# A decoder step on one Trainium2 core: the set-up of the prompt's recurrences moved into the last column chunk of the projection to z

## The chip, the cores and the metric

The kernel runs on one core of a Trainium2 chip, as one launch. The metric is device time in microseconds (us); less is better. The core has five engines that each work through a program of their own, in order, and meet at semaphores: TensorE (PE in the profile), VectorE (DVE), ScalarE (ACT), GpSimd (POOL) and SyncE (SP), which here only issues DMAs.

## The reference

One step of a two-layer decoder trunk, for a prompt of 1024 rows and 8 sample rows. In each layer a normalised input is multiplied by one wide weight matrix, and the columns of the product z feed four kinds of heads:

```python
h = _rmsnorm(x, prm['norm_pre_mix'][l])
z = h @ prm['w_in'][l]                       # 1024 x 3740
(rq, rk, rv, rg, mq, mk, mv, mi, mf, mo, gqkv, ga, gbeta, gg, nq, nkv, ngate) = jnp.split(z, IN_SPLITS, axis=-1)
o_ret, ret_S = _retention(_rope(heads(rq), pos), _rope(heads(rk), pos) * scale, heads(rv), ...)
o_ml, ml_C, ml_n, ml_m = _mlstm(heads(mq), heads(mk) * scale, heads(mv), mi + b_i, mf + b_f, ...)
gconv, gdn_conv = _causal_dwconv(st['gdn_conv'], gqkv, prm['gdn_conv_w'][l])
gq, gk, gv = jnp.split(jax.nn.silu(gconv), 3, axis=-1)
decay = -jnp.exp(gdn_A_log) * jax.nn.softplus(ga + dt_bias)
o_g, gdn_S = _gated_delta(_l2norm(heads(gq)) * scale, _l2norm(heads(gk)), heads(gv), decay, sigmoid(gbeta), ...)
```

Retention, mLSTM and gated DeltaNet are recurrences over blocks of the prompt. Before the first block they need quantities of all blocks: log forget gates and log decays, their running sums within a block, running maxima, and the chain of the mLSTM's shift m from block to block. All of these come from 16 columns of z (mi, mf, ga, gbeta) and some parameters. That is the set-up that is moved here. Two feed-forward and projection stages follow in each layer and aren't touched.

## The kernel before, in words

A layer is a chain of stages, and at the end of each all engines meet and its semaphores are cleared (`kit.clear`). The first two matter here.

**Stage 1, `project_in` (from L427).** z is made in 8 chunks of 468 columns (464 in the last), in the order `CHUNKS = (4, 5, 6, 0, 1, 2, 3, 7)` (L434). A chunk has 9 tiles of rows: eight of the prompt (t = 0 to 7) and one with the sample rows (t = 8). Tiles are numbered n = 9 i + t, so n = 0 to 71. A tile is 24 matmuls (16 for t = 8) into bank n % 8 of PSUM (L565 to L570): the product is made of high and low parts of both operands. ACT copies tiles t = 0, 2, 4, 6 out of PSUM (L608) and DVE tiles t = 1, 3, 5, 7, 8 (L659, L656 and L657); SP stores them to DRAM (L538).

The weights of the next chunk are split while a chunk is computed. After its work on tile t, ACT makes the high part of row block t (L600) and DVE the low part (L646). PE waits for `lo_ready` before it uses each of the eight blocks, in the first tile of the next chunk.

The depthwise convolution over gqkv runs beside this, for the 8 row tiles j of the prompt, at tile numbers written out by hand:

```python
conv_in = {29 + 5 * j: j for j in range(NT)}      # L435: SP loads the four taps (L518)
conv_act = {33 + 5 * j: j for j in range(NT)}     # ACT and DVE: silu, squares
conv_scale = {34 + 5 * j: j for j in range(NT)}   # DVE: l2 norm
```

At `conv_in[n]` SP first waits until tile n is out of PSUM and, for j > 0, for `x_silu` of j - 1 (there is one buffer, `zs`). POOL multiplies the four taps (L580) and adds in pairs (L581, L582). In DVE's program the waits and work of `conv_act` (L665 to L672) stand behind the copy of tile n and ahead of the low part of row block t:

```python
dve.wait_ge(S("conved"), j + 1)
link(V.tensor_tensor(zs[:, 0], zs[:, 0], zs[:, 2], ALU.add), S("taps_added"))
dve.wait_ge(S("x_tanh"), j + 1)
link(V.scalar_tensor_tensor(x, x, 1.0, zs[:, 0], ALU.add, ALU.mult), S("x_silu"))
```

**Stage 2, `recurrent_prompt` (from L2246).** SP loads the gates' parameters and columns (`gates_in`), the heads of block 0 (`heads_in(0)`) and nine tables (`tables_in`), then values and heads of blocks 0 and 1, then sends decays and maxima as rows through DRAM (L1547, L1507). Then come 85 small loads for the sample rows (`data.load`, handed in as `beside`), and behind them `heads_in(2)`. DVE (L1943 to L1998), ACT and PE (L1616 to L1627) do the set-up, each step waiting for another engine's. Then the loop over blocks begins, with t = -1, which only prepares block 0: rope (L2138 to L2159), the masked decays from the rows (L2161, L2165), and L2198, the first use of both scores and decays.

Of the kernel before, what the change touches and what calls it, by code (L numbers as in the profile page):

```python
# [112 lines left out]
def program(nc, io):  # L113
    with ExitStack() as ctx:
# [33 lines left out]
        for l in range(DEPTH):  # L148
            with ExitStack() as c:
                h_hi = sb(c, "h_hi", [P, KD, ROWS], F32R)  # L150
                h_lo = sb(c, "h_lo", [P, KD, ROWS], F32R)
                project_in(kit, env, io, l, h_hi, h_lo)
            kit.next_stage()
            if io.get("mixers", True):
                mixers(kit, env, io, l)
# [271 lines left out]
def project_in(kit, env, io, l, h_hi, h_lo):  # L427
# [22 lines left out]
    A_TILES, V_TILES = (0, 2, 4, 6), (1, 3, 5, 7, SAMPLE)  # L450

# [8 lines left out]
    with ExitStack() as c:  # L460
# [5 lines left out]
        raw = sb("zi_raw", [P, 3 * PART, ZC])  # L466
        w_hi = sb("zi_whi", [P, 2, KD, ZC], F32R)
        w_lo = sb("zi_wlo", [P, 2, KD, ZC], F32R)
# [4 lines left out]
        low_z = sb("zi_low", [NB, ZC])  # L473
        zs = h[:].rearrange("p a k n -> p (a k n)").rearrange("p (j n) -> p j n", n=768)
# [7 lines left out]
        with nc.Block(no_gpsimd_drain=True) as b:  # L482
            @b.sync
            def _(sp):
# [39 lines left out]
                for i in range(NZ):  # L524
                    for t in range(TT):
# [26 lines left out]
            def _(pe):  # L552
                for i in range(NZ):
                    for t in range(TT):
# [3 lines left out]
                        if n >= NBK:  # L558
                            z_wait(pe, n - NBK)
                        for k in range(KD):  # L560
# [3 lines left out]
                            out, c0 = ps[:, n % NBK, 0:span(i)], slice(0, span(i))  # L564
                            nc.tensor.matmul(out, rows_hi, w_hi[:, i % 2, k, c0], start=(k == 0), stop=False)  # L565
                            if t == SAMPLE:
                                m = nc.tensor.matmul(out, rows_hi, w_lo[:, i % 2, k, c0], start=False, stop=(k == KD - 1))
                                continue
                            nc.tensor.matmul(out, rows_hi, w_lo[:, i % 2, k, c0], start=False, stop=False)  # L569
                            m = nc.tensor.matmul(out, rows_lo, w_hi[:, i % 2, k, c0], start=False, stop=(k == KD - 1))  # L570
                        m.then_inc(S("z_summed"), 1)

# [14 lines left out]
            def _(act):  # L587
                def h_high(t):
# [3 lines left out]
                def high(i, k):  # L592
# [7 lines left out]
                    A.activation(w_hi[:, i % 2, k, 0:span(i)], raw[:, part(i, k), 0:span(i)], ACT.Copy).then_inc(S("hi_ready"), 1)  # L600

                def chunk(i, t):
                    n = i * TT + t
                    if t in A_TILES:
# [3 lines left out]
                        A.activation(zo[:, n % NZO, 0:span(i)], ps[:, n % NBK, 0:span(i)], ACT.Copy).then_inc(S("z_by_act"), 1)  # L608
                    if n in conv_act:
# [22 lines left out]
            def _(dve):  # L632
# [11 lines left out]
                def low(i, k):  # L644
                    dve.wait_ge(S("hi_ready"), KD * i + k + 1)
                    V.tensor_tensor(w_lo[:, i % 2, k, 0:span(i)], raw[:, part(i, k), 0:span(i)], w_hi[:, i % 2, k, 0:span(i)].bitcast(F32),  # L646
                                    ALU.subtract).then_inc(S("lo_ready"), 1)

                def chunk(i, t):
                    n = i * TT + t  # L650
                    if t in V_TILES:
# [21 lines left out]
                    if n in conv_scale:  # L673
# [5 lines left out]
                        link(V.tensor_tensor(qk, qk, bc(ss8[:, 1], 8, [P, 8, HD]), ALU.mult), S("x_scaled"))  # L679
                    if t < KD and i + 1 < NZ:  # L680
# [2941 lines left out]
```

## Time and profile before

| what | value |
| --- | --- |
| time, median of 3 runs | 4123.53 us (4115.71 to 4125.43) |
| the profiled execution: its own time | 4113.04 us |
| the profiled execution: its span | 4111.3 us |
| PE busy | 3677.8 us, 89% of the span |
| DVE, ACT, POOL busy | 1908.6, 1260.1, 411.4 us |

The span is what the profiler saw of the program from its first to its last instruction. The stages follow one another, so a stage that gets shorter makes the program shorter by as much, whatever the mean load of its engines is. Each stage comes twice, once for each layer; the rows below are of the first layer, unless a time above 2000 us shows that they are of the second.

### The profile page before, as it was taken

The page shows a single profiled execution, that of the slowest core. Times are in us where ns is not written, and L with a number is a line of the kernel's source. Part 1 is how long each engine was busy: PE and PEld are TensorE (multiplying, and loading weights), DVE is VectorE, ACT ScalarE, POOL GpSimd, SP SyncE. Part 2 cuts the span into 40 slices and gives each one's busy share as a digit, 9 for nine tenths or more (in the row PEclk, how much of TensorE's full clock was granted, in tenths as well). Part 3 has the DMA queues.
Part 4 walks back from the last instruction along what each step waited for, and adds up shares of the span by engine and source line. Part 5 has one row for each costly group of instructions (what it writes and reads, how often), then busy time and mean ns, then how long its engine had stood idle before and what let it go on. Part 6 is the DMA issues. An engine that isn't in the chain of part 4 may idle for free. (4 is left out here: it accounts for less than half of the span.)

```text
span 4111.3 us, 55178 instructions
## 1 busy us (share of the span) xinstructions
PE 3677.8 (89%) x22004; PEld 3151.8 (77%) x22004; DVE 1908.6 (46%) x3752; ACT 1260.1 (31%) x2863; POOL 411.4 (10%) x287
## 2 busy tenths in 40 slices
PE   5999697698979999999979996967798999999998
PEld 3888587446668999997768885854465799999875
DVE  3234487663444333335541336875533543333345
ACT  2111265452222212124331113645422321121333
POOL 0035101002100000000000550010021100000000
PEclk9999799798989999999989997978898999999999
DMA  7344332306332222255542433332252422222653
GB/s 241 130 145 148 100 110 83 103 7 221 161 123 90 65 75 64 76 189 192 199 156 92 165 129 110 99 96 58 90 213 94 152 64 78 62 78 62 231 180 134
DMA packets 304475, 499.98 MB, mean 122 GB/s; under 512 B 66757, under 2 KB 228325, under 8 KB 299632
## 3 DMA queue, kind: packets, MB, share of 16 engines
q1 hardware_dynamic: 298955, 421.21, 32.1%
q0 software_dynamic: 4608, 67.11, 4.0%
q10 hardware_dynamic: 656, 8.13, 0.6%
q8 instruction: 175, 2.87, 0.3%
q14 instruction: 81, 0.66, 0.1%
HBM read 395.16 MB, written 116.52 MB: 124 GB/s over the span
## 5 line engine op out<-in xcount | busy, mean ns | idle before, releaser
L1042 PE MATMUL ps<-h_hi,fu_hi 128*128 128x344 f32 x2112 | 682.3, 323 | 10.1 <-DVE h_lo L1266 7.3
L1044 PE MATMUL ps<-h_hi,fu_lo 128*128 128x344 f32 x2112 | 677.5, 321 | 0.0
L1043 PE MATMUL ps<-h_lo,fu_hi 128*128 128x344 f32 x2112 | 677.1, 321 | 0.0
L565 PE MATMUL ps<-zi_whi,h_hi 128*128 128x468 f32 (+1 forms) x1152 | 433.4, 376 | 49.6 <-DVE zi_wlo L646 49.6
L1042 PEld LDWEIGHTS ps<-h_hi,fu_hi 128*128 128x128 f32 x2112 | 398.1, 188 | 14.1 <-DVE h_lo L1266 7.8
L1044 PEld LDWEIGHTS ps<-h_hi,fu_lo 128*128 128x128 f32 x2112 | 398.8, 189 | 0.0
L1043 PEld LDWEIGHTS ps<-h_lo,fu_hi 128*128 128x128 f32 x2112 | 398.2, 189 | 0.0
L569 PE MATMUL ps<-zi_wlo,h_hi 128*128 128x468 f32 (+1 forms) x1024 | 384.5, 375 | 0.0
L570 PE MATMUL ps<-zi_whi,h_lo 128*128 128x468 f32 (+1 forms) x1024 | 384.1, 375 | 0.0
L1068 PE MATMUL ps<-fd_whi,fd_fhi 128*128 128x512 f32 x704 | 276.6, 393 | 15.0 <-DVE fd_flo L1283 14.2
L565 PEld LDWEIGHTS ps<-zi_whi,h_hi 128*128 128x128 f32 x1152 | 217.6, 189 | 79.2 <-DVE h_lo L642 50.8
L1070 PE MATMUL ps<-fd_whi,fd_flo 128*128 128x512 f32 x704 | 275.3, 391 | 0.0
L1069 PE MATMUL ps<-fd_wlo,fd_fhi 128*128 128x512 f32 x704 | 274.6, 390 | 0.0
L570 PEld LDWEIGHTS ps<-zi_whi,h_lo 128*128 128x128 f32 x1024 | 193.4, 189 | 25.4
L569 PEld LDWEIGHTS ps<-zi_wlo,h_hi 128*128 128x128 f32 x1024 | 193.6, 189 | 24.7
L1277 DVE TENSOR_TENSOR fd_wlo<-w_ahead,fd_whi 128x1024 fp32r<-128x1024 f32 x88 | 107.7, 1224 | 176.8 <-ACT fd_whi L1131 176.8
L1356 DVE TENSOR_TENSOR fu_f<-fu_c,ps 128x344 f32<-128x344 f32 x132 | 67.2, 512 | 239.6 <-PE ps L1044 187.2
L608 ACT ACTIVATE zi_z<-ps 128x468 f32<-128x468 f32 (+1 forms) x64 | 35.7, 559 | 450.6 <-PE ps L570 450.6
L646 DVE TENSOR_TENSOR zi_wlo<-zi_raw,zi_whi 128x468 fp32r<-128x468 f32 (+1 forms) x128 | 96.9, 764 | 165.0 <-ACT zi_whi L600 163.9
L1344 DVE TENSOR_SCALAR fu_c<-fu_g,fu_side 128x1024 f32<-128x1024 f32 x44 | 33.1, 753 | 301.2 <-ACT fu_g L1176 301.1
L1068 PEld LDWEIGHTS ps<-fd_whi,fd_fhi 128*128 128x128 f32 x704 | 132.6, 188 | 51.0 <-DVE fd_wlo L1277 18.6
L580 POOL TENSOR_TENSOR zi_h<-zi_h,zi_cw 128x768 f32<-128x768 f32 x64 | 123.0, 1922 | 464.6 <-DMA zi_h<-z 460.9
(624 smaller groups left out, 6736.4 us busy)
## 6 DMA issues: line engine op xcount, KB each, us to landing
w_ahead<-w_ffn_down SPq DMA_DIRECT2D x44, 1024.0 KB, 5.5
z<-zi_z SPq DMA_DIRECT2D x112, 234.0 KB
zi_h<-z SPq DMA_DIRECT2D x64, 384.0 KB, 4.6
f_all<-fu_f SPq DMA_DIRECT2D x44, 516.0 KB, 3.3
w_ahead<-w_ffn_gate SPq DMA_DIRECT2D x44, 512.0 KB, 4.8
w_ahead<-w_ffn_up SPq DMA_DIRECT2D x44, 512.0 KB, 6.1
fd_raw<-w_ffn_down SPq DMA_DIRECT2D x22, 1024.0 KB, 5.7
zi_raw<-w_in SPq DMA_DIRECT2D x24, 936.0 KB, 5.5
```

The costliest lines, as they stand in the source:

```text
L565: nc.tensor.matmul(out, rows_hi, w_hi[:, i % 2, k, c0], start=(k == 0), stop=False)
L569: nc.tensor.matmul(out, rows_hi, w_lo[:, i % 2, k, c0], start=False, stop=False)
L570: m = nc.tensor.matmul(out, rows_lo, w_hi[:, i % 2, k, c0], start=False, stop=(k == KD - 1))
L580: link(G_.tensor_tensor(zs[:, k], zs[:, k], cw[:, k, :], ALU.mult))
L646: V.tensor_tensor(w_lo[:, i % 2, k, 0:span(i)], raw[:, part(i, k), 0:span(i)], w_hi[:, i % 2, k, 0:span(i)].bitcast(F32), ALU.subtract).th ...
L1042: nc.tensor.matmul(out, up_hi[f % 2][:, j, k, :], h_hi[:, k, seg], start=(k == 0), stop=False)
L1043: nc.tensor.matmul(out, up_hi[f % 2][:, j, k, :], h_lo[:, k, seg], start=False, stop=False)
L1044: m = nc.tensor.matmul(out, up_lo[f % 2][:, j, k, :], h_hi[:, k, seg], start=False, stop=(k == KD - 1))
L1068: nc.tensor.matmul(out, hi, w_hi[:, q, part], start=(f == 0), stop=False)
L1069: nc.tensor.matmul(out, hi, w_lo[:, q, part], start=False, stop=False)
L1070: m = nc.tensor.matmul(out, lo, w_hi[:, q, part], start=False, stop=(f == NF - 1))
L1277: V.tensor_tensor(w_lo[:, q], raw(pp)[:, f % 2], w_hi[:, q].bitcast(F32), ALU.subtract).then_inc(S("w_low"), 1)
```

## The change

The set-up leaves `recurrent_prompt` and goes into `project_in`, between the tiles of the last chunk (n = 63 to 71, `FINAL` = 63). Its tiles get fixed places at the top of SBUF, over the buffers of the weights, which are free once the last weights are split. The last chunk uses six PSUM banks, and the set-up the other two. The convolution is moved forward: its tiles come every 4 tiles of z and no longer every 5, so that it is done before the last chunk.

```diff
-    conv_in = {29 + 5 * j: j for j in range(NT)}
-    conv_act = {33 + 5 * j: j for j in range(NT)}
-    conv_scale = {34 + 5 * j: j for j in range(NT)}
+    conv_in = {29 + 4 * j: j for j in range(NT)}
+    conv_act = {32 + 4 * j: j for j in range(NT)}
+    conv_scale = {33 + 4 * j: j for j in range(NT)}
+    FINAL = (NZ - 1) * TT
+    def bank(n):
+        return n % NBK if n < FINAL else (n - FINAL) % 6
...
             @b.sync
+                        if n == FINAL - 1:
+                            sp.wait_ge(S("lo_ready"), KD * NZ)
+                            setup.tables(sp)
+                            for k in range(NZO):
+                                sp.wait_ge(S(f"z_stored{k}"), 16 * len(range(k, FINAL, NZO)))
+                            setup.gate_columns(sp)
+                            sp.wait_ge(S("x_stored0"), 16)
+                            sp.wait_ge(S("z_summed"), FINAL)
+                            setup.first_heads(sp)
+                        if n == FINAL + 5:
+                            setup.rows_out(sp, 0)
+                        if n == FINAL + 6:
+                            setup.rows_back(sp, 0)
+                        if n == FINAL + 7:
+                            setup.rows_out(sp, 1)
+                setup.rows_back(sp, 1)
+                setup.all_in(sp)
...
             @b.tensor
+                        if n == FINAL + 2:
+                            z_wait(pe, users[6][-1])
+                            setup.pe_sums(pe)
+                        if n == FINAL + 3:
+                            z_wait(pe, users[7][-1])
+                            setup.pe_rows(pe)
+                        if n == FINAL + 4:
+                            setup.pe_max(pe)
+                        if n == FINAL + 5:
+                            setup.pe_ends(pe)
+                        if n == FINAL + 7:
+                            setup.pe_mu(pe)
...
             @b.scalar
+                    if n == FINAL + 1:
+                        setup.act_gates(act, link)
+                    if n == FINAL + 3:
+                        setup.act_decays(act, link)
+                    if n == FINAL + 5:
+                        setup.act_shifts(act, link)
...
             @b.vector
+                    if n == FINAL + 1:
+                        setup.dve_gates(dve, link)
+                    if n == FINAL + 2:
+                        setup.dve_decays(dve, link)
+                    if n == FINAL + 3:
+                        setup.dve_scan(dve, link)
+                    if n == FINAL + 4:
+                        setup.dve_max(dve, link)
+                        setup.dve_shifts(dve, link)
+                    if n == FINAL + 7:
+                        setup.dve_rows(dve, link)
...
+    def pe_sums(self, pe):
+        S, T, R, ps = self.kit.sem, self.kit.nc.tensor, self.R, self.env["ps"]
+        pe.wait_ge(S("lf_g"), 1)
+        T.matmul(ps[:, 6, 0:64], R.upper[:], R.qa[:, LF:G + 1].rearrange("p a t h -> p (a t h)"), start=True, stop=True)
+        T.matmul(ps[:, 6, 64:96], R.ones[:], R.qa[:, G].rearrange("p t h -> p (t h)"), start=True, stop=True).then_inc(S("sums"), 1)
...
+    def dve_gates(self, dve, link):
...
+        dve.wait_ge(S("gates_in"), self.ldg.n)
+        dve.wait_ge(S("tables_in"), self.ldc.n)
+        link(V.memset(R.ones[:], 1.0))
+        link(V.memset(R.scan[:], -3.0e38))
+        link(V.memset(R.mp[:, 0], 0.0))
...
 def prompt_sync(kit, env, io, l, R, sp, beside, zk, zq):
...
-    heads_in(0)
...
     values_in(0)
     heads_in(1)
     values_in(1)
-    for k, ready in enumerate(("decay_rows", "max_rows")):
-        sp.wait_ge(S(ready), 1)
-        sp.dma_start(env["r_rows"][k].rearrange("t (h n) -> (t h) n", h=H), R.rows[:, k]).then_inc(S("rows_stored"), 16)
-    sp.wait_ge(S("rows_stored"), 32)
-    rows_in(0)
-    rows_in(1)
     beside(Loads(sp, env["kept"]))
...
     link(V.tensor_copy(R.mprev[:], R.mp[:, NT]))
-    link(V.tensor_scalar(R.gains[:, 0:3:2], R.gains[:, 0:3:2], 0.5, None, ALU.mult))
     link(V.tensor_copy(R.gain[:, :, 1, :], R.gains[:, 1, :].unsqueeze(1).to_broadcast([P, 2, 256])))
...
     dve.wait_ge(S("cleared"), 1)
```

The new methods of `PromptSetup` hold the moved lines. `tables` issues 13 loads (`c_upper`, four gate vectors, `c_xi`, `c_last`, `c_maskT`, `c_lev`, `c_levT`, `c_rope`, three gains), `gate_columns` two (8 columns of z each, all 1024 rows), and `first_heads` three, which were `heads_in(0)`. `dve_gates` goes on with the 12 operations of L1950 to L1962, of which the eleventh signals `lf_g`. The 19 loads at the head of `prompt_sync` are gone; on DVE its part of the stage keeps two copies and the wait for the cleared states ahead of its loop.

DVE's program before, around the last low parts for chunk 6 (the rows with `zi_wlo`; the last of them belongs to tile n = 52, the row with `zi_low` is tile 53, and the rows with `zi_h` and `zi_xc` are the convolution's `conv_act`):

```order
L659 COPY zi_z<-ps 128x468
L646 TENSOR_TENSOR zi_wlo<-zi_raw,zi_whi 128x468 x2
L659 COPY zi_z<-ps 128x468
L646 TENSOR_TENSOR zi_wlo<-zi_raw,zi_whi 128x468
L656 COPY zi_low<-ps 8x468
L657 TENSOR_TENSOR zi_z<-ps,zi_low 8x468
L665 TENSOR_TENSOR zi_h<-zi_h 128x768
L667 SCALAR_TENSOR_TENSOR zi_xc<-zi_xc,zi_h 128x768
```

The same place in DVE's program of the change:

```order
L709 COPY zi_z<-ps 128x468
L696 TENSOR_TENSOR zi_wlo_0_483<-zi_raw_481,zi_whi_0_482 128x468 x2
L709 COPY zi_z<-ps 128x468
L715 TENSOR_TENSOR zi_h<-zi_h 128x768
L717 SCALAR_TENSOR_TENSOR zi_xc<-zi_xc,zi_h 128x768
L718 TENSOR_TENSOR zi_sq<-zi_xc 128x512
L721 TENSOR_REDUCE zi_ss_489<-zi_sq 128x8
L722 TENSOR_SCALAR zi_ss_489<-zi_ss_489 128x8
L696 TENSOR_TENSOR zi_wlo_0_483<-zi_raw_481,zi_whi_0_482 128x468
L706 COPY zi_low<-ps 8x468
```

The last low part for chunk 6 stood ahead of a `conv_act`, and now stands behind one (that of j = 5).

SP's program before, from the last stores of z (L538) over the end of stage 1 (the branches) into stage 2:

```order
L538 DMA z<-zi_z 128x464 x4
L538 DMA z<-zi_z 8x464
L522 DMA g_conv<-zi_xc 128x768
L482 UNCONDITIONAL_BRANCH
L2252 UNCONDITIONAL_BRANCH
L80 DMA r_gates<-mlstm_b_i 128x4
L80 DMA r_gates<-mlstm_b_f 128x4
L80 DMA r_gates<-gdn_dt_bias 128x4
L80 DMA r_gates<-gdn_A_log 128x4
L80 DMA r_zsm<-z 128x8x8 x2
L80 DMA r_upper<-c_upper 128x128
```

SP's program of the change, from the last of the 13 table loads to the end of stage 1 (`r_zsm` are the gate columns, L1604 sends rows out, L1611 brings them back):

```order
L80 DMA r_gains_462<-gdn_norm 128x256
L80 DMA r_zsm_464<-z 128x8x8 x2
L80 DMA r_xq_475<-g_conv 128x512
L80 DMA r_zq_474<-z 128x512 x2
L550 DMA z<-zi_z 128x464
L534 DMA g_conv<-zi_xc 128x768
L550 DMA z<-zi_z 128x464 x5
L1604 DMA r_rows<-r_rows_472 32x128
L550 DMA z<-zi_z 128x464
L1611 DMA r_brow_473<-r_rows 128x512 x2
L550 DMA z<-zi_z 128x464
L1604 DMA r_rows<-r_rows_472 32x128
```

The loads of the set-up stand ahead of all nine stores of the last chunk, the gate columns behind the tables, and the second trip of rows stands among the last stores.

## Rows read from the trace of the kernel before

**Rows 1.** Stretches: us, busy us of each engine, granted clock, DMA share, GB/s.

```profile
92.00:448.00 356.00, 355.06 (x1664) 314.01 (x1664) 119.87 (x175) 62.30 (x109) 107.45 (x56) 1.00 0.41 140
448.00:475.00 27.00, 3.08 (x12) 2.15 (x13) 12.54 (x62) 3.62 (x6) 1.75 (x5) 0.56 0.68 184
```

**Rows 2.** Timeline of DVE, set-up and first block: start, us, instruction, idle before and releaser.

```profile
452.44 0.17 DVE L1943 MEMSET r_ones<- 128x128 f32 x1 [3.93 <-PEq L110]
458.05 0.19 DVE L1950 TENSOR_TENSOR r_qa<-r_zsm,r_gates 128x32 f32<-128x32 f32 x1 [4.81 <-DMA r_upper<-c_upper]
461.74 0.19 DVE L1961 SCALAR_TENSOR_TENSOR r_qa<-r_qa,r_gates 128x32 f32<-128x32 f32 x1
...
476.90 0.69 DVE L2138 TENSOR_TENSOR r_ta<-r_zq,r_rope 128x512 f32<-128x512 f32 x1
...
483.63 0.69 DVE L2161 TENSOR_TENSOR r_w<-r_brow,r_maskT 128x512 f32<-128x512 f32 x1 [3.93 <-DMA r_brow<-r_rows]
...
486.49 0.69 DVE L2198 TENSOR_TENSOR r_NLT<-ps,r_w 128x512 f32<-128x512 f32 x1 [0.98 <-ACT r_w L1895]
```

**Rows 3.** Timeline of POOL in stage 1.

```profile
249.71 7.93 POOL L580 TENSOR_TENSOR zi_h<-zi_h,zi_cw 128x768 f32<-128x768 f32 x4 [202.99 <-DMA zi_h<-z]
...
266.51 2.04 POOL L584 TENSOR_TENSOR zi_ss<-zi_ss,mhalf 128x8 f32<-128x8 f32 x1 [4.74 <-DVE zi_ss L672]
275.40 7.90 POOL L580 TENSOR_TENSOR zi_h<-zi_h,zi_cw 128x768 f32<-128x768 f32 x4 [6.84 <-DMA zi_h<-z]
...
422.38 7.61 POOL L580 TENSOR_TENSOR zi_h<-zi_h,zi_cw 128x768 f32<-128x768 f32 x4 [6.34 <-DMA zi_h<-z]
...
432.00 1.84 POOL L582 TENSOR_TENSOR zi_h<-zi_h 128x768 f32<-128x768 f32 x1
```

**Rows 4.** Timeline of DVE around the first `conv_act`.

```profile
261.81 0.96 DVE L665 TENSOR_TENSOR zi_h<-zi_h 128x768 f32<-128x768 f32 x1 [1.74 <-POOL zi_h L582]
...
263.75 0.96 DVE L667 SCALAR_TENSOR_TENSOR zi_xc<-zi_xc,zi_h 128x768 f32<-128x768 f32 x1 [0.99 <-ACT zi_xc L614]
...
266.40 0.65 DVE L646 TENSOR_TENSOR zi_wlo<-zi_raw,zi_whi 128x468 fp32r<-128x468 f32 x1
```

**Rows 5.** Timeline of DVE: the copies of tiles 62 and 71 out of PSUM.

```profile
403.22 0.64 DVE L656 COPY zi_low<-ps 8x468 f32<-8x468 f32 x1 [1.04 <-PE ps L567]
...
447.22 0.63 DVE L656 COPY zi_low<-ps 8x464 f32<-8x464 f32 x1 [2.70 <-PE ps L567]
```

**Rows 6.** Timeline of SP's queue: when each DMA was issued, and how long issuing took.

```profile
268.48 1.88 SPq L518 DMA_DIRECT2D zi_h<-z  x4
...
454.15 1.06 SPq L80 DMA_DIRECT2D r_zsm<-z  x2
455.25 1.25 SPq L80 DMA_DIRECT2D r_upper<-c_upper  x1
...
457.96 0.43 SPq L80 DMA_DIRECT2D r_rope<-c_rope  x1
...
463.04 0.43 SPq L80 DMA_DIRECT2D r_vr<-z  x1
...
478.29 1.76 SPq L1507 DMA_DIRECT2D r_brow<-r_rows  x4
...
513.47 0.33 SPq L80 DMA_DIRECT2D r_xq<-g_conv  x1
```

**Rows 7.** Timeline of PE: the first use of the heads of block 2.

```profile
521.13 0.60 PE L1602 MATMUL ps<-ident,r_xq 128*128 128x128 f32 x4
```

**Rows 8.** DMAs issued from 448 to 475 us: count, size, median us to landing.

```profile
r_zsm<-z SPq DMA_DIRECT2D x2, 32.0 KB, 3.1
```

**Rows 9.** DMAs issued from 510 to 530 us, in the same columns.

```profile
r_zq<-z SPq DMA_DIRECT2D x4, 256.0 KB, 6.8
```

**Rows 10.** Stretches where stage 1 of layer 2 starts, as in Rows 1.

```profile
2111.00:2114.00 3.00, 3.00 (x9) 2.56 (x9) 2.38 (x4) 2.58 (x4) 0.00 (x0) 0.56 1.03 402
2114.00:2117.00 3.00, 3.00 (x16) 2.66 (x15) 2.71 (x3) 1.91 (x3) 0.00 (x0) 1.00 0.62 220
```

More of the change, by code:

```diff
@@ L450, in project_in @@
     A_TILES, V_TILES = (0, 2, 4, 6), (1, 3, 5, 7, SAMPLE)
+    def bank(n):
+        return n % NBK if n < FINAL else (n - FINAL) % 6
+    users = [[n for n in range(NZ * TT) if bank(n) == k] for k in range(NBK)]
     def z_wait(eng, n):
@@ L557, in _ @@
                             pe.wait_ge(S("h_low"), t + 1)
[L558 to L559 removed]
+                        before = [u for u in users[bank(n)] if u < n]
+                        if before:
+                            z_wait(pe, before[-1])
                         for k in range(KD):
@@ L1450, in __init__, with sb @@
         self.fq, self.fk = sb("fq", NT, H), sb("fk", NT, H)
-        def nc_t(name, shape, dt):
-            return nc.sbuf_tensor(name, shape, dt, allow_name_mangling=True)
-        self.scan = ctx.enter_context(nc_t("r_scan", [32, 2, 64 + P], F32))
-        self.rows = ctx.enter_context(nc_t("r_rows", [32, 2, P], F32))
-        self.brow = sb("brow", 2, 2, H, P)
+        self.scan = at("r_scan", [32, 2, 64 + P])
+        self.rows = at("r_rows", [32, 2, P])
+        assert at.at <= self.start + RAW_BYTES
+        at = Place(nc, self.start + RAW_BYTES, l)
+        self.brow, self.zq, self.xq = at("r_brow", [P, 2, 2, H, P]), at("r_zq", [P, 2, 4, 256]), at("r_xq", [P, 2, 8, HD])
+        assert at.at <= TOP
+class PromptTiles:
+    def __init__(self, nc, ctx, states, E):
+        def sb(name, *shape):
+            return ctx.enter_context(nc.sbuf_tensor("r_" + name, [P, *shape], F32, allow_name_mangling=True))
+        self.upper, self.maskT, self.last, self.ones, self.lev, self.lev0T, self.xi = E.upper, E.maskT, E.last, E.ones, E.lev, E.lev0T, E.xi
+        self.rope, self.gains, self.gates, self.zsm, self.qa, self.ends, self.mp, self.ml = E.rope, E.gains, E.gates, E.zsm, E.qa, E.ends, E.mp, E.ml
+        self.fq, self.fk, self.scan, self.rows, self.brow, self.zq, self.xq = E.fq, E.fk, E.scan, E.rows, E.brow, E.zq, E.xq
+        self.Sret, self.Caug, self.Sgdn, self.mprev = states.Sret, states.Caug, states.Sgdn, states.mprev
+        self.vr, self.vm, self.gz = sb("vr", 2, 256), sb("vm", 2, H, HD + 1), sb("gz", 2, 3, 256)
         self.ta, self.tb, self.qk = sb("ta", 8, HD), sb("tb", 8, HD), sb("qk", 2, 8, HD)
@@ L1986, in prompt_vector @@
-    for t in range(NT):
-        link(V.tensor_tensor(R.ml[:, t], R.ends[:, 0, t], R.mp[:, t], ALU.max))
-        link(V.tensor_tensor(R.mp[:, t + 1], R.ml[:, t], R.ends[:, 1, t], ALU.add))
-    link(V.tensor_tensor(qa[:, MU], qa[:, MXM], R.mp[:, 0:NT], ALU.max), S("mu"))
-    link(V.tensor_tensor(qa[:, GIN], R.mp[:, 0:NT], qa[:, MU], ALU.subtract))
-    link(V.tensor_tensor(qa[:, WEND], qa[:, CROW], R.ml[:], ALU.subtract))
-    link(V.tensor_tensor(qa[:, GEND], R.mp[:, 0:NT], R.ml[:], ALU.subtract))
```

300 lines of the change are left out of this document (181 added, 119 removed).

## The prediction

> **What bounds the kernel now.** I read the stretches first, since the change touches two stages only. In stage 1 PE is busy 355.1 of 356 us at full clock: nothing but matmuls sets its length, and DVE (120 us), ACT (62) and POOL (107) look idle enough to take more [rows 1]. In the 27 us behind it PE is busy 3.1 us, at about half the clock: this is the set-up, a chain of small steps from engine to engine, and nothing covers it [rows 1]. The timeline of DVE gives its length: stage 2 begins at 452.44, the gates wait for their loads until 458.05, rope of block 0 starts at 476.90, the rows from DRAM release L2161 at 483.63, and the first use of scores and decays together is at 486.49, 34.05 us into the stage [rows 2]. That is what the change can win. But the timelines of POOL and SP show that stage 1 has a second chain, which the busy times hide: the rounds of the convolution. All steps below are for one layer, in the clock of layer 1.
>
> **Cost 1: the convolution comes every 4 tiles.** A round goes: SP issues four loads, POOL starts 6.9 us later (268.48 to 275.40) [rows 3, 6]; POOL multiplies and adds, and DVE follows 12.1 us after POOL's start (249.71 to 261.81) [rows 3, 4]; DVE's add, ACT's tanh and DVE's silu take 2.9 us (261.81 to 263.75 + 0.96) [rows 4]. Only then may SP issue the next loads, for there is one buffer. So a round lasts 21.9 us at least. Tiles 62 and 71 leave PE 44.0 us apart, one chunk of 8 x 24 + 16 = 208 matmuls [rows 5]: 5.08 us for a tile, 3.4 for a sample tile. Five tiles are 23.7 to 25.4 us and hold a round. Four are 18.6 to 20.3 us and don't.
>
> The lateness adds up, and DVE carries it. Its waits stand ahead of low parts in its program. The first loads don't move, so the first round still ends (silu) at 264.7. SP adds 0.4 us, and where the tile that it must see copied is one of DVE's (37, 41, 57), DVE first does squares (1.7 us, 264.7 to 266.40 [rows 4]), a low part and the copy (0.65 each): 3.4 us in all. With 19.0 us from issue to "conved" and 2.9 to silu, the rounds end:
> j = 1 (issued 265.1) at 287.0; j = 2 (290.4) at 312.3; j = 3 (315.7) at 337.6; j = 4 (338.0) at 359.9; j = 5 (360.3) at 382.2.
> Round 5 stands at tile 52, ahead of the last low part for chunk 6, which is then done at 382.2 + 1.7 + 0.65 = 384.6. PE ends tile 53 at 403.2 - 44.0 = 359.2 [rows 5] and gets through seven blocks by 363.6. It stalls for 21.1 us.
> Then PE ends chunk 6 at 424.3. Round 6 is issued at 386.3 and ends at 408.2. Round 7 is issued at 411.6 and ends at 433.5. It stands at tile 60: squares to 435.2, low part to 435.9, a copy, POOL's power (2.04 us [rows 3]) and the scaling to 438.2, the last low part of all at 438.9. PE needed it at 428.7: a second stall, 10.3 us. Together 31.4.
>
> **Cost 2: the gates, and the set-up's own work.** SP's loads for the set-up stand behind the store of tile 62, which DVE copies behind that last low part: 440.6. The 13 tables take 8.1 us to issue (1.25 for `c_upper`, 1.7 for the gate vectors from 452.4 to 454.15, 5.1 for the rest from 457.96 to 463.04) [rows 2, 6], the gate columns 0.5 to the second, and 3.1 to land [rows 8]: 452.3. DVE's fills are 0.8 us, and from the first addition to the end of L1961 are 3.9 us [rows 2]: `lf_g` comes at 457.0. PE is through with tile 65 at 449.8 and stands at `pe_sums`: 7.2 us. Behind PE are the tiles 66 to 71, so nothing covers it. The set-up's ten matmuls and transposes are at most 3.1 us, at half the clock [rows 1]; I take 2.5. After such a stop PE restarts slowly: 9 matmuls in 3 us at a granted 0.56, then 16 at 1.00 [rows 10]; I take 2.0 us, once. Behind the two stalls of cost 1 the same loss is hidden, as DVE is later still. ACT's and DVE's steps in tiles 66 to 70 are covered by 5 us of matmuls each.
>
> **Cost 3: the end of the stage.** Before, 5.2 us pass from tile 71 in PSUM (447.22) to stage 2 (452.44) [rows 2, 5]. Now the maxima go out behind tile 70: 1.2 us for transpose and copy, 0.4 for SP, some 3.1 for the store (no row for it alone; the nearest [rows 8]), and 5.3 for the way back (478.29 to 483.63) [rows 2, 6]: 10.0 us, 6.6 behind tile 71, and about 1 for the meeting of the engines: 7.6. That is 2.4 more. Between nothing and 4 more is possible.
>
> Stage 1 so ends 31.4 + 7.2 + 2.5 + 2.0 + 2.4 = 45.5 us later.
>
> **The gain.** Stage 2 has left: POOL's clearing, 1.75 us [rows 1]; rope, 2.8 (476.90 to 483.63 less the wait of 3.93) [rows 2]; from L2161 to L2198 2.9 us, or 0.5 more as PE's scores now follow rope directly. So L2198 comes after 7.9 us and not 34.05: 26.2 gained. It doesn't all stay. `heads_in(2)` was issued 61.0 us into the stage and used at 68.7 (513.47, 521.13) [rows 6, 7]. What stands ahead of it on SP's queue loses only the set-up: 1.75, 15 loads of 0.5, and 33.4 for the sample's loads (480.05 to 513.47) [rows 6] leave it at 42.6. It is now wanted at 68.7 - 26.2 = 42.5. The last of its loads is issued 0.8 later, and lands 6.8 after that [rows 9], as it is queued behind the sample's states: 7.7 us. The shortest landing that I have, 3.1, would give 4.0. I take 7: PE stands there with all of its program behind it. The gain is 19 us.
>
> **Sum.** 45.5 - 19 = 26.5 us worse a layer, 53 in both. On the profiled execution that is 4113.0 + 53 = 4166. The median of the runs shown is 10.5 above that execution, and on it the sum is 4176.5.
>
> **A rule on POOL and DVE, weighed.** The four multiplications took 7.93 and 7.90 us while DVE had splits and copies, and 7.61 in the last chunk, where it had none; from 422.38 to 433.84 the whole of POOL's part took 11.5, not 12.1 [rows 3]. With DVE standing still in each round, rounds may be 0.6 us shorter: seven of them make 4.5 us a layer, and the time 4167.5. The Trainium skill (SBUF — State Buffer, section "Who interferes with whom") says that a DVE instruction with two inputs in SBUF and a GpSimd instruction that reads SBUF exclude one another for their whole length. By that rule POOL's part would always be the short one here. The rows agree in sign, not by a whole instruction. I leave the sum, and lower the range.
>
> **Rivals.**
> 1. The convolution keeps up. If a round fitted into 20.3 us, cost 1 would be gone. SP would come to the tables at 404.9, `lf_g` would come at 421.3 against tile 65 at 418.5: 2.8 us; with 2.5 and 2.4 that is 7.7, less 19: 11.3 faster a layer, 4101. For it: POOL's times are rough. Against it: POOL's start and DVE's release 12.1 us later are other engines' events too, and the sum 6.9 + 12.1 + 2.9 must lose 1.6 us and more. 7%.
> 2. Everything is covered, heads too: 26.2 a layer, 4071. It needs rival 1 and no wait for gates. 2%.
> 3. Rounds of about 20 us: the stalls of cost 1 shrink to some 8 to 14 us, and cancel the gain: 4112 to 4136, no change. 4%.
> 4. Rounds grow. The four loads are 1.5 MB, and where the weights of the next chunk are in flight they land later; at 1.5 us more a round the last low part comes 10 us later: 4197. 8%.
> 5. The forecast: the two stalls, the wait for gates, the shorter stage 2. 79%.
>
> **Numbers.** The low end takes the short POOL part (-4.5), loads that land 0.6 sooner (6.34 of idle on POOL before the last round [rows 3]; -4), heads that land fast (-3) and no longer tail (-2): 13 a layer, 27 in both, 4150. The high end takes 0.5 us more a round (+3.5), tables that land behind the gate columns (+1), and the full wait for heads (+1): 32 a layer, 4188. With the spread of the runs of before (4115.7 to 4125.4) I say 4147 to 4193. This range leaves out rivals 1 to 3 and a good part of rival 4. A measurement of this kernel tells a change from none at about 0.3%, 12 us. Faster: rivals 1 and 2, 9%. Same: 4%. Slower: 87%.
>
> **What the profile after would show.** Cost 1: in both layers PE idle for about 20 us at the first tile of chunk 6 and about 10 at that of chunk 7, released by DVE's low part; POOL's starts 22 to 25.5 us apart; DVE idle, released by POOL's pair sums, in every round. If PE has no such idle time, cost 1 is wrong and with it the sign. Cost 2: some 7 us of PE idle ahead of the first set-up matmul, released by DVE's `r_qa`. Gain: L2198's successor 8 us into stage 2, and a new wait of PE for the DMA of `r_xq` or `r_zq` at block 2. If that wait is missing, the time is up to 14 us lower.

## The result and the profile after

The kernel with the change took 4176.6 us (median of 4 runs, 4174.0 to 4180.9) and the kernel before it, beside it, 4121.0: 1.0132 times as long, with a 95% interval of 1.0115 to 1.0150. That is 1.3% slower, 55 us. The profiled execution took 4177.5 us, with a span of 4175.7.

Where the time went is read best at two places that each layer has: POOL's first clearing (`r_vm`) starts stage 2, and POOL's eighth power (`r_r`) stands near its end. Timeline of POOL, before, layer 1 (start, us, instruction, idle before and releaser), of which the first power is shown too:

```profile
452.34 0.53 POOL L1578 MEMSET r_vm<- 128x520 f32 x1 [11.76 <-POOLq L110]
543.55 2.28 POOL L1588 TENSOR_TENSOR r_r<-r_ss,mhalf 128x12 f32<-128x12 f32 x1 [89.46 <-DVE r_ss L2231]
```

The same of the kernel after:

```profile
495.26 0.53 POOL L1827 MEMSET r_vm<- 128x520 f32 x1 [60.74 <-POOLq L110]
570.38 2.27 POOL L1837 TENSOR_TENSOR r_r<-r_ss,mhalf 128x12 f32<-128x12 f32 x1 [73.06 <-DVE r_ss L2403]
```

Stage 2 starts 42.9 us later, and its first power comes 75.1 us into the stage and not 91.2, so 16.1 us come back. The eighth power (716.43 before, 743.07 after) keeps this: 26.6 us net. In layer 2 stage 1 grows by 44.7 us, stage 2 shrinks by 16.1. The sum of both layers is 55.3 us, and the medians differ by 55.6.

Stretches of stage 1 after the change, columns as in [rows 1]:

```profile
92.00:448.00 356.00, 331.10 (x1522) 290.59 (x1521) 106.29 (x169) 59.16 (x105) 104.86 (x56) 0.96 0.41 137
448.00:495.00 47.00, 34.40 (x153) 29.65 (x151) 16.12 (x70) 5.61 (x10) 0.00 (x0) 0.90 0.29 92
360.00:370.00 10.00, 4.82 (x18) 3.09 (x16) 4.44 (x9) 0.18 (x1) 6.48 (x4) 0.79 0.87 256
430.00:440.00 10.00, 5.29 (x13) 4.08 (x14) 6.20 (x11) 1.15 (x3) 2.03 (x1) 0.53 0.10 32
```

Where PE did 1664 matmuls in [rows 1], it now does 1522, and two short stretches show why: it idles, and what it does runs at a granted clock of 0.79 and 0.53. PE's waits between 240 and 494 us (engine, tile, line, releaser: us in all, times, longest):

```profile
PE ps L595 <- DVE zi_wlo L696: 24.8, 6, 14.8
PE ps L1624 <- DVE r_qa L1697: 5.8, 1, 5.8
```

The first is cost 1, the low parts: 17.2 us of it at the start of chunk 6 and 7.1 at that of chunk 7. The second is cost 2, the gates. Their maker is seen on DVE, around round 5:

```profile
376.69 0.96 DVE L715 TENSOR_TENSOR zi_h<-zi_h 128x768 f32<-128x768 f32 x1 [10.55 <-POOL zi_h L624]
378.63 0.96 DVE L717 SCALAR_TENSOR_TENSOR zi_xc<-zi_xc,zi_h 128x768 f32<-128x768 f32 x1 [0.98 <-ACT zi_xc L658]
...
381.28 0.65 DVE L696 TENSOR_TENSOR zi_wlo<-zi_raw,zi_whi 128x468 fp32r<-128x468 f32 x1
```

DVE stands 10.55 us ahead of the convolution's addition, and the last low part for chunk 6 comes right behind this round, at 381.28. PE's next matmul starts at 381.98, with 14.82 us of idle time before it. Timeline of POOL, against [rows 3], the first, second and last round:

```profile
249.13 7.92 POOL L622 TENSOR_TENSOR zi_h<-zi_h,zi_cw 128x768 f32<-128x768 f32 x4 [202.76 <-DMA zi_h<-z]
...
272.07 7.62 POOL L622 TENSOR_TENSOR zi_h<-zi_h,zi_cw 128x768 f32<-128x768 f32 x4 [4.38 <-DMA zi_h<-z]
...
416.32 7.60 POOL L622 TENSOR_TENSOR zi_h<-zi_h,zi_cw 128x768 f32<-128x768 f32 x4 [6.98 <-DMA zi_h<-z]
```

Seven rounds take 416.32 - 249.13 = 167.2 us, 23.9 each. They are from 21.4 to 25.7 us long.

Stage 2 on DVE after the change, against the last row of [rows 2] (L2198 is L2370 now):

```profile
495.30 0.52 DVE L2169 COPY r_m<-r_mp 128x4 f32<-128x4 f32 x1 [5.68 <-PEq L110]
...
503.51 0.69 DVE L2370 TENSOR_TENSOR r_NLT<-ps,r_w 128x512 f32<-128x512 f32 x1 [1.38 <-PE ps L1963]
...
544.34 0.69 DVE L2309 TENSOR_TENSOR r_ta<-r_zq,r_rope 128x512 f32<-128x512 f32 x1 [4.39 <-DMA r_zq<-z]
```

L2370 stands 8.2 us into the stage instead of 34.05. The last row is the rope of block 2, which waits for heads that SP issued from 537.50 on.

### The profile page after: what moved, and what is told of

It reads as the page before. It is cut to its first block and busy times, and to the rows that moved or that the text cites. A ratio compares the mean times of both kernels' runs of the same rounds, so it can differ in the third digit from the quotient of the medians.

```text
span 4175.7 us, 55186 instructions
## 1 busy us (share of the span) xinstructions
PE 3709.9 (89%) x22004; PEld 3171.0 (76%) x22004; DVE 1893.4 (45%) x3752; ACT 1259.0 (30%) x2863; POOL 406.3 (10%) x287
## 3 DMA queue, kind: packets, MB, share of 16 engines
q1 hardware_dynamic: 298955, 421.21, 31.4%
## 5 line engine op out<-in xcount | busy, mean ns | idle before, releaser
L1103 PE MATMUL ps<-h_hi,fu_hi 128*128 128x344 f32 x2112 | 681.9, 323 | 11.5 <-DVE h_lo L1327 7.3
L595 PE MATMUL ps<-zi_whi,h_hi 128*128 128x468 f32 (+1 forms) x1152 | 442.3, 384 | 99.9 <-DVE zi_wlo L696 99.6
L600 PEld LDWEIGHTS ps<-zi_whi,h_lo 128*128 128x128 f32 x1024 | 197.6, 193 | 25.8
L1129 PEld LDWEIGHTS ps<-fd_whi,fd_fhi 128*128 128x128 f32 x704 | 132.9, 189 | 51.2 <-DVE fd_wlo L1338 18.7
L1237 ACT ACTIVATE fu_g<-ps 128x344 f32<-128x344 f32 x132 | 60.1, 457 | 348.2 <-PE ps L1105 348.2
L1192 ACT ACTIVATE fd_whi<-w_ahead 128x1024 fp32r<-128x1024 f32 x88 | 93.2, 1059 | 219.5 <-PE ps L1131 152.8
```

What stands on the lines that cost most here:

```text
L595: nc.tensor.matmul(out, rows_hi, w_hi[i % 2][:, k, c0], start=(k == 0), stop=False)
L600: m = nc.tensor.matmul(out, rows_lo, w_hi[i % 2][:, k, c0], start=False, stop=(k == KD - 1))
L1103: nc.tensor.matmul(out, up_hi[f % 2][:, j, k, :], h_hi[:, k, seg], start=(k == 0), stop=False)
L1129: nc.tensor.matmul(out, hi, w_hi[:, q, part], start=(f == 0), stop=False)
L1192: A.activation(w_hi[:, q], raw(pp)[:, f % 2], ACT.Copy).then_inc(S("w_high"), 1)
```

## The experiments

The theory: stage 1 is longer because a round of the convolution over one buffer is longer than four tiles of z, and DVE carries the lateness to the low parts; the gates' loads add a smaller wait; stage 2 gives less than its set-up because the heads of block 2 come late. The rivals: the set-up's work in the last chunk is what costs; or the low parts' place in the queue; or only a convolution that runs up to the last chunk is late.

All runs, as ratios to the kernel before on the same chip, and, from the profiled executions, how much longer (+) stage 1 and stage 2 are than before in layers 1 and 2. These shifts are worked out as above, from the start of `r_vm` and the eighth `r_r`; for layer 2, `r_vm` counts from a power of POOL near the end of layer 1 (L1220, at 2076.76 us of the kernel before). The untouched stages between took 9 to 17 us longer in all these executions than in the profiled one of before, which was itself 8 to 17 us under its medians; so the shifts of the two stages alone are compared with the ratios.

| kernel | median us | ratio, 95% interval | stage 1 | stage 2 |
| --- | --- | --- | --- | --- |
| the change | 4176.6 | 1.0132 (1.0115 to 1.0150) | +42.9, +44.7 | -16.3, -16.1 |
| 1 spacing alone | 4189.5 | 1.0156 (1.0136 to 1.0176) | +31.6, +31.2 | +0.9, +3.2 |
| 2 earlier start | 4113.0 | 0.9963 (0.9949 to 0.9977) | +8.3, +7.7 | -15.6, -15.2 |
| 3 weights first | 4171.1 | 1.0111 (1.0091 to 1.0132) | +39.5, +40.2 | -16.0, -16.2 |
| 4 heads between | 4168.5 | 1.0109 (1.0085 to 1.0132) | +41.2, +41.3 | -19.9, -18.8 |
| 5 shorter round | 4123.1 | 0.9987 (0.9975 to 0.9999) | +13.1, +14.4 | -16.5, -16.4 |
| 6 spacing 4, early | 4166.5 | 1.0100 (1.0080 to 1.0120) | +36.0, +34.4 | -15.9, -17.8 |
| 7 heads and rows | 4099.7 | 0.9927 (0.9910 to 0.9944) | +9.0, +7.0 | -25.9, -25.9 |
| 8 gates early too | 4082.1 | 0.9893 (0.9875 to 0.9911) | +2.7, +3.2 | -28.5, -27.9 |
| 9 old spacing | 4121.0 | 0.9980 (0.9966 to 0.9993) | +15.3, +15.3 | -18.7, -17.2 |

**1. Spacing alone**, on the kernel before:

```diff
-    conv_in = {29 + 5 * j: j for j in range(NT)}
+    conv_in = {29 + 4 * j: j for j in range(NT)}
```

and `conv_act`, `conv_scale` at 32 + 4j and 33 + 4j.

> The kernel before with one edit: the convolution comes every 4 tiles of z and not every 5 (loads at 29 + 4j, silu at 32 + 4j, scale at 33 + 4j). The set-up stays in stage 2. Theory (the convolution's round over one buffer lasts 21 to 25 us and four tiles 18.6 to 20.3): PE idles at the first tiles of chunks 6 and 7, released by DVE's low parts, 25 to 31 us a layer as in the kernel after, nothing else changes, and the time is 4121 + 52 = 4173 us (4165 to 4183). Rival (the longer stage 1 of the kernel after comes from the set-up's work among the tiles of the last chunk, its loads and its meetings of engines): the spacing costs little, 4121 to 4130 us.

Measured: 4189.5 us, 1.0156. One number per line costs at least as much as the whole change did (the two intervals overlap). The time lies above the expected 4165 to 4183: stage 1 grew by 31.6 and 31.2 us, where 52 us for both layers were expected. The waits of PE between 240 and 494 us:

```profile
PE ps L565 <- DVE zi_wlo L646: 25.4, 6, 14.7
```

The idle time is near that of the kernel after (24.8), but the stage grows by 31.6 us, so 6.2 us more. Two stretches, in which the two stalls end, show slow matmuls:

```profile
380.00:390.00 10.00, 7.57 (x30) 6.64 (x31) 5.18 (x11) 1.52 (x3) 2.04 (x1) 0.74 0.46 144
...
430.00:440.00 10.00, 4.38 (x10) 3.32 (x11) 6.47 (x11) 2.05 (x4) 2.03 (x1) 0.50 0.07 25
```

At full clock PE starts a matmul every 0.21 us (44.0 us for 208 [rows 5]); here PE did 10 in 4.38 busy us and not 21, at a granted 0.50. The theory holds for the spacing, but the stall has a slow part beside the idle one, which the expectation left out. The rival of the set-up falls, for the larger part: of the 42.9 us in the kernel after, 31.6 are there without it, and 11.3 are left for it.

**2. Earlier start**, on the kernel after. Row tile j of the columns that the convolution reads is complete with tile 18 + j of z, so its loads need no later store. Silu and scale stand at 25 + 5j and 26 + 5j.

```diff
-    conv_in = {29 + 4 * j: j for j in range(NT)}
+    conv_in = {21 + 5 * j: j for j in range(NT)}
...
-                    if j == 0:
-                        for k in range(NZO):
-                            sp.wait_ge(S(f"z_stored{k}"), 16 * len(range(k, 3 * TT, NZO)))
-                    else:
+                    for k in range(NZO):
+                        sp.wait_ge(S(f"z_stored{k}"), 16 * len(range(k, 2 * TT + j + 1, NZO)))
+                    if j:
                         sp.wait_ge(S("x_silu"), j)
```

> The kernel after with the convolution back at every 5 tiles but started 8 tiles earlier (loads at 21 + 5j, silu at 25 + 5j, scale at 26 + 5j); the loads of row tile j wait for the stores of tiles 0 to 18 + j only, since they need no later ones. The last round stands at tile 60, as in the kernel after. Theory (the spacing is the cause): rounds of 21 to 23 us fit five tiles, both stalls at chunks 6 and 7 go (24.8 us a layer), PE's wait ahead of the set-up's first matmul shrinks from 5.8 to about 3, and the time is 4176.6 - 2 x 28 = 4120 us (4108 to 4130). Rival A (the convolution is late because it must be done before the last chunk, or its loads and POOL collide with the weights of the next chunk): stalls of 10 us and more a layer stay, over 4145 us. Rival B (the stall gives back less, as PE then waits elsewhere at the end of the stage): 4135 to 4150.

Measured: 4113.0 us, 0.9963: faster than the kernel before. PE has no wait for a low part; of the waits between 200 and 462 us two are left, the meeting at the end of the stage and the gates:

```profile
PE ps L1850 <- PEq L110: 7.1, 1, 7.1
PE ps L1623 <- DVE r_qa L1696: 3.8, 1, 3.8
```

Stage 1 is 34.6 us shorter than in the kernel after (8.3 against 42.9): what the spacing had cost in run 1 (31.6) comes back, and the wait for the gates is 2.0 us shorter. Rivals A and B fall.

**3. Weights first**, on the kernel after: in ACT's and DVE's programs `high(i + 1, t)` and `low(i + 1, t)` stand ahead of `if n in conv_act:`.

> The kernel after with the high and low part of the next chunk's weights placed ahead of the convolution's silu in the programs of ACT and DVE at each tile; spacing 4 as it is. Theory (the chain of eight rounds over one buffer is the bound, and the queue order only says where its lateness shows): the wait at the first tile of chunk 6 shrinks from about 15 us to under 5, since the last low part for it now stands ahead of round 5, but the last low part for chunk 7 (tile 61) still stands behind round 7, which ends when it ended before; the wait at chunk 7 grows to 20 us or more, and the time stays at 4176 us (4166 to 4182). Rival (the low part's place behind the silu is the fault, not the rounds): both waits go, 4125 us.

Measured: 4171.1 us, 1.0111. PE's waits for low parts between 240 and 494 us:

```profile
PE ps L595 <- DVE zi_wlo L696: 23.4, 3, 19.8
```

The first stall has shrunk to 3.6 us, the second has grown from 7.1 to 19.8 (18.5 in layer 2, where 20 or more were expected): the lateness has only moved. Stage 1 gained 3.4 and 4.5 us. The rival of the queue's order falls.

**4. Heads between**, on the kernel after:

```diff
+    class Between(Loads):
+        def __call__(self, out, in_, slow=False):
+            Loads.__call__(self, out, in_, slow)
+            if self.n == 16 * 40:
+                heads_in(2)
-    beside(Loads(sp, env["kept"]))
+    beside(Between(sp, env["kept"]))
...
-            heads_in(t + 2)
+            if t:
+                heads_in(t + 2)
```

> The kernel after with the three loads of the heads of block 2 issued after the 40th of the 85 sample loads in stage 2 and not behind all of them. Theory (PE waits for these loads because SP's queue reaches them 42.2 us into the stage): PE's waits of 6.0 and 9.9 us for them in the two layers go, and the time falls by 12 to 16 us to 4162 (4158 to 4168). Rival (another late transfer takes its place: the rows of block 2 or the sample's own loads): 4176, no change.

Measured: 4168.5 us, 1.0109. Stage 2 gained 3.6 and 2.7 us more, where the theory had 6.0 and 9.9 and the rival nothing: PE's wait for heads is gone, and another stands in its place. DVE's waits between 520 and 560 us:

```profile
DVE r_w L2339 <- DMA r_brow<-r_rows: 3.6, 1, 3.6
```

These are the rows of block 2, which still stood behind all the sample loads. The time alone would not have told this from no effect (the interval overlaps that of the change, and 4168.5 lies just above the expected 4158 to 4168); the stage does. Both expectations are half right, and run 7 was made from it.

**5. Shorter round**, on the kernel after, with spacing 4 from tile 29 as it is:

```diff
-                        link(V.tensor_tensor(zs[:, 0], zs[:, 0], zs[:, 2], ALU.add), S("taps_added"))
+                        link(V.tensor_tensor(acc[:], zs[:, 0], zs[:, 2], ALU.add), S("taps_added"))
...
-                        sp.wait_ge(S("x_silu"), j)
+                        sp.wait_ge(S("taps_added"), j)
...
+                        if n in conv_in:
+                            conv_loads(conv_in[n])
                         z_wait(sp, n)
...
-                        if n in conv_in:
-                            conv_loads(conv_in[n])
```

tanh and silu read `acc`.

> The kernel after, spacing 4 and start at tile 29 as they are, with a shorter round: the sum of the taps goes into a buffer of its own (3 KB), so that SP may load the next taps behind DVE's addition and not behind silu, and SP issues these loads ahead of its wait for the copy of tile n and not behind the store. Theory (length of the round against four tiles): the round is 6.2 (loads) + 11.5 (POOL) + 1.0 (DVE's addition) and about 0.5 for the queues = 19.2 us, while four tiles are 18.6 to 20.3: both stalls shrink to under 5 us together, the last round ends at about 403 in layer 1, and the time is about that of the kernel that starts earlier, 4113 us plus its share of late loads, 4112 to 4126. Rival A (POOL or the transfers are slower when they follow each other closely, so rounds stay over 21 us): 4150 to 4176. Rival B (the convolution's end near the last chunk is what costs, whatever its rounds): 4176.

Measured: 4123.1 us, 0.9987. POOL's timeline, rounds 1 to 3:

```profile
266.78 7.93 POOL L623 TENSOR_TENSOR zi_h<-zi_h,zi_cw 128x768 f32<-128x768 f32 x4 [2.75 <-DMA zi_h<-z]
...
286.27 8.50 POOL L623 TENSOR_TENSOR zi_h<-zi_h,zi_cw 128x768 f32<-128x768 f32 x4 [0.93 <-DMA zi_h<-z]
...
306.57 8.53 POOL L623 TENSOR_TENSOR zi_h<-zi_h,zi_cw 128x768 f32<-128x768 f32 x4 [1.20 <-DMA zi_h<-z]
```

The rounds are 20.5 us long on average (387.95 - 244.70, over seven), not 19.2: POOL's own part grew. PE's waits for low parts are 2.3 and 4.2 us in the two layers, not 24.8 and 25.9. The last round still ends near the last chunk, so rival B falls; so does A.

**6. Spacing 4, early**, on kernel 2: 21 + 4j, 24 + 4j, 25 + 4j.

> The kernel of the earlier start, with the convolution every 4 tiles again: loads at 21 + 4j, silu at 24 + 4j, scale at 25 + 4j. Its last round stands at tile 52, eight tiles ahead of the one in the kernel after and far from the last chunk. Theory (spacing): rounds of 21 to 25 us make the last of them end some 20 us behind tile 52, and the last low part for chunk 6 stands behind it: one stall of 18 to 24 us at the first tile of chunk 6 and a slow restart, none at chunk 7, so 4113 + 2 x 25 = 4163 us (4150 to 4175). Rival (only a convolution that runs up to the last chunk is late): 4113, the same as with spacing 5.

Measured: 4166.5 us, 1.0100. Between 200 and 490 us PE waits for low parts as follows:

```profile
PE ps L594 <- DVE zi_wlo L695: 21.3, 7, 15.3
```

The 15.3 us are at the first tile of chunk 6, where one stall of 18 to 24 was expected; the rest are small waits at this and earlier chunks, and chunk 7 has none. The convolution ends eight tiles sooner than in kernel 2, and yet stage 1 is 27.7 and 26.7 us longer. Not where it ends, but how fast its rounds are wanted decides.

**7. Heads and rows**, on kernel 2: as in run 4, with `rows_in(2)` behind `heads_in(2)`.

> The kernel of the earlier start, with the heads and the rows of block 2 issued after the 40th of the 85 sample loads. Theory (what stage 2 doesn't give back of the 25.9 us is the lateness of these five loads on SP's queue): the first POOL power of the stage comes at 66 us and not at 75, stage 2 gives 24 to 26 us a layer and not 15.5, and the time is 4113 - 2 x 9 = 4095 us (4090 to 4100). Rival (the sample's own loads come late for it, or DVE's rope takes the place): 4105 to 4113.

Measured: 4099.7 us, 0.9927. The first power of stage 2:

```profile
461.31 0.53 POOL L1832 MEMSET r_vm<- 128x520 f32 x1 [60.33 <-POOLq L110]
526.57 2.28 POOL L1842 TENSOR_TENSOR r_r<-r_ss,mhalf 128x12 f32<-128x12 f32 x1 [63.20 <-DVE r_ss L2408]
```

It comes at 65.3 us (75.4 in kernel 2), and stage 2 gives 25.9 us in both layers: all that the first use of scores and decays had gained. The theory's stage is met to 0.7 us; the time is at the upper end.

**8. Gates early too**, on kernel 7:

```diff
+                        if n == FINAL - 2:
+                            sp.wait_ge(S("lo_ready"), KD * NZ)
+                            setup.tables(sp)
+                            for k in range(NZO):
+                                sp.wait_ge(S(f"z_stored{k}"), 16 * len(range(k, FINAL - 1, NZO)))
+                            setup.gate_columns(sp)
                         if n == FINAL - 1:
-                            sp.wait_ge(S("lo_ready"), KD * NZ)
-                            setup.tables(sp)
+                            setup.more_tables(sp)
```

`tables` keeps `c_upper` and the gate vectors; DVE waits for `more_tables` ahead of `max_cols`.

> As the kernel before this one, and the set-up's loads split: c_upper, the four gate vectors and the gate columns are issued at tile 61 (they need the last low part and the stores up to tile 61), the eight other tables at tile 62 with a semaphore of their own. Theory (PE's waits of 3.8 and 3.0 us ahead of the set-up's first matmul come from 13 table loads on SP's queue): these waits go, with a part of the slow restart behind them, and the time falls by 6 to 12 us to 4086 (4082 to 4092). Rival (DVE's and ACT's gate steps are behind their own work at tile 64, or a later meeting of the set-up takes the place of the wait): no change against the kernel before this one.

Measured: 4082.1 us, 0.9893: 1.1% faster than the kernel before, and by the ratios 14 us faster than kernel 7 (the medians differ by 17.6). PE's wait for `lf_g` is gone in both layers. Stage 1 gained 6.3 and 3.8 us, and stage 2, of which nothing was changed, another 2.6 and 2.0. The theory holds, with a gain above its range of 6 to 12.

**9. Old spacing**, on the kernel after: the three lines as before the change.

> The kernel after with the convolution's three lines as they were before the change: loads at 29 + 5j, silu at 33 + 5j, scale at 34 + 5j. Its rounds 6 and 7 then stand among the set-up's steps, at tiles 63 and 68 of the last chunk. Theory (the spacing alone made the change a loss; the set-up doesn't need the convolution out of its way): no stall at chunks 6 and 7; the two rounds take 3.6 us of DVE each at tiles that have 5 us, so the set-up's chain is late by 0 to 4 us a layer, and the time is that of the kernel that starts earlier, 4113, up to 4121. Rival (DVE's waits for POOL stand in the set-up's chain and hold up PE at its meetings): 4125 to 4140.

Measured: 4121.0 us, 0.9980. No wait for a low part; the theory holds at the end of its range. PE has a new wait in the set-up, 4.6 us in layer 1 and 2.2 in layer 2:

```profile
PE ps L1638 <- DVE r_scan L1720: 4.6, 1, 4.6
```

Against kernel 2 stage 1 is 7.0 and 7.6 us longer. PE waits for `r_scan`, the running maxima, and DVE's timeline shows where they lose time. First kernel 2, then run 9 (the same line), then POOL in run 9:

```profile
430.49 2.16 DVE L1719 TENSOR_TENSOR r_scan<-r_scan 32x128 f32<-32x128 f32 x7
429.62 8.45 DVE L1720 TENSOR_TENSOR r_scan<-r_scan 32x128 f32<-32x128 f32 x7
425.81 7.74 POOL L622 TENSOR_TENSOR zi_h<-zi_h,zi_cw 128x768 f32<-128x768 f32 x4 [10.71 <-DMA zi_h<-z]
```

DVE begins the seven steps sooner than in kernel 2, and they take 8.45 us and not 2.16 (6.07 in layer 2), beside POOL's multiplications and additions, which last until 437.3. So neither DVE's work for the convolution (the theory) nor its waits for POOL (the rival) made the maxima late, but POOL's part of round 7, which runs beside DVE's small steps (in kernel 2 POOL stands still there). How the rest of the 7.0 us came about was not measured. The spacing of the change spares this, for 31.6 us.

## Why the prediction was right, step by step

**Cost 1.** The mechanism is shown by runs 1, 2, 3, 5 and 6 together: it comes with the spacing, goes with it, moves with the queue's order and shrinks with the round. Its size was a little too large. From silu of round 0 to that of round 7 I had 168.8 us; it was 166.9 (263.84 to 430.69). PE's first matmul on the last block of weights of chunk 7, in the kernel before, the kernel after and run 1:

```profile
407.39 0.37 PE L565 MATMUL ps<-zi_whi,h_hi 128*128 128x464 f32 x1
436.24 0.76 PE L595 MATMUL ps<-zi_whi,h_hi 128*128 128x464 f32 x1 [1.65 <-DVE zi_wlo L696]
437.15 0.76 PE L565 MATMUL ps<-zi_whi,h_hi 128*128 128x464 f32 x1 [1.64 <-DVE zi_wlo L646]
```

In the kernel after it is 28.9 us late, where I had 31.4. Within a round, the loads took longer than my 6.9 us (7.3 on average, up to 8.0 from issue to POOL) and POOL less than my 12.1 (11.5). Behind this matmul PE was slow: up to 441.00 its matmuls stood 0.39 us apart and not 0.21, which is the clock of 1.2 GHz and not 2.4, and cost 2.2 us. I had called such a loss hidden, "as DVE is later still", and in the kernel after that was right for both stalls: what PE lost behind the first made the second shorter, and what it lost behind the second made the wait for the gates shorter, since both of these ends are set by DVE. In run 1 no gates follow, and there the loss behind the second stall, 2.9 us (until 443.42), adds to the stage. So it is luck that my 31.4 meets the 31.6 of run 1: that is 29.8 of lateness at the last block, 2.9 of slow matmuls behind it, and 1.1 less from tile 71 to stage 2.

**The rule on POOL and DVE.** I left POOL's part at 12.1 and took the short part only for the low end. In the kernel after the four multiplications took 7.5 to 7.6 us in six of eight rounds, those in which DVE stood, and 7.9 in two. The Trainium skill (SBUF — State Buffer, "Who interferes with whom") would have given this short part for every round in which DVE stands, and the trace agrees: it was the better guide here than my mean of the rows before.

**Cost 2.** I had 7.2 of wait, 2.5 of set-up on PE and 2.0 of restart; the wait was 5.8 in both layers. The tables took 6.65 us to issue (437.88 to 444.53) and not 8.1: `c_upper` took 1.25 in [rows 6], and now 0.33, and the nine behind the gate vectors 4.4 and not 5.1. They are 14 loads (1 + 4 + 9) and not 13, as I had counted them; the times came from rows, so this changes no sum. When PE reaches the set-up's first matmul at 455.12, it is 28.9 + 2.2 + 5.8, some 36.8 us late, against 31.4 + 7.2 = 38.6. From there to the last matmul of tile 71 (446.73 before, 487.81 after) another 4.2 come: the set-up's matmuls and a restart, for which I had 4.5.

**Cost 3.** From tile 71 in PSUM (488.32) to stage 2 (495.30) it was 7.0 us, not 7.6; before, 5.2 [rows 2, 5]. That is 1.8 more, and not 2.4. With it the terms make 36.8 + 4.2 + 1.8, the 42.9 of layer 1 to 0.1 us. In layer 2, with 44.7, they were not read one by one.

**The gain.** At the first use of scores and decays it was 25.8 and not 26.2. The wait for the heads was 6.0 and 9.9 us, where I had 7. But 16.3 and 16.1 us of stage 2 came back, and not 19. This is the term that I had wrong: I had sized only PE's idle time. From the transposes of `r_xq` to those of `r_zq` PE took 7.7 us (544.29 to 551.99), and 4.8 before (521.13 to 525.93). It had no idle time in them, but was slow: after the 6.0 us of waiting its granted clock was 0.57 from 545 to 555 us, with 60 matmuls in 10 busy us. By the first power of POOL, the gain of 25.8 had shrunk to 16.1, so the late loads cost 9.7 us in layer 1; of this, 6.0 + 2.9 are accounted for so. Run 7, which has heads and rows in time, gives it back.

**Sum.** 45.5 - 19 = 26.5 was predicted, 26.6 and 28.6 measured: stage 1 was 2.6 and 0.8 us better than forecast, and stage 2 gave 2.7 and 2.9 us less. The sum hit better than its terms: that the two misses nearly cancel in layer 1 is luck. So is 4176.5 forecast against 4176.6 measured, as the forecast was added to a median of three runs (4123.5) and the kernel before has 4121.0 by four; the forecast of 53 us stands against 55.6.

## What to carry to other kernels

Before work is pulled forward, find the chain of one round (loads, work, release of the buffer) and compare its length with the spacing, not the engines' busy shares: POOL was busy 107 of 356 us and yet couldn't go any faster. When a hand-written schedule must end sooner, look first whether it can start sooner; the true dependence here allowed eight tiles, and that made the same move a gain. Look also whether it must end sooner at all: with the old spacing (run 9) nothing was lost, at 0.9980. And a stage that gets shorter needs its loads sooner: all that stands behind a long block of loads in the queue has to be asked, the second transfer after the first is mended as well.

## What the runs showed of the hardware

**POOL and DVE.** DVE's low part (two inputs in SBUF) takes 0.65 us alone [rows 4]. Beside POOL's multiplications it took far more. Timeline of DVE in run 5:

```profile
286.37 4.48 DVE L697 TENSOR_TENSOR zi_wlo<-zi_raw,zi_whi 128x468 fp32r<-128x468 f32 x2
290.76 0.63 DVE L710 COPY zi_z<-ps 128x468 f32<-128x468 f32 x1
291.32 1.73 DVE L697 TENSOR_TENSOR zi_wlo<-zi_raw,zi_whi 128x468 fp32r<-128x468 f32 x1
```

2.24 and 1.73 us for a low part, and 0.63 for a copy from PSUM right between them; POOL's four took 8.50 us beside this and 7.6 beside an idle DVE. So both engines lose, and DVE by 1.1 to 1.6 us for each low part, where one multiplication of POOL is 1.9 us. This is what made run 5's rounds 1.3 us longer than expected, at least in part. Run 9 shows the same for small operations with both inputs in SBUF: seven that took 2.16 us took 8.45 beside POOL, 0.9 more for each.

**The clock behind a wait.** Here a wait of PE cost more than its idle time, unless a later wait hid it. In the two stretches of run 1 in which its stalls end, PE's granted clock was 0.74 and 0.50, and the stage lost 6 us more than the idle time. Stage 2 shows the other side. Kernel 7, from 10 to 20 us into the stage:

```profile
471.00:481.00 10.00, 8.66 (x44) 7.62 (x45) 4.73 (x8) 1.10 (x2) 0.00 (x0) 0.50 0.23 58
```

Kernel 8, the same stretch:

```profile
465.00:475.00 10.00, 7.53 (x65) 6.24 (x64) 6.50 (x13) 2.71 (x5) 0.00 (x0) 1.00 0.21 49
```

Kernel 8 had the full clock here, and did 65 matmuls and not 44. That goes with the 2.6 us that stage 2 gained without a change to it; that it is the cause is not shown. Why the clock rose sooner there, the runs don't tell: PE idled for 7.2 and 7.4 us ahead of the stage, and there is one profiled execution of each.
